# A two-layer encoder trunk on one core: first modulation round by halves of the features, eight PSUM banks in the input projection, another VectorE order, last activation ahead of the next weight parts

### Which function is being tuned?

```python
mod = silu(c) @ ada_w[layer] + ada_b[layer]            # 1024 x 6144: six rows sh_m sc_m g_m sh_f sc_f g_f
h = rms_norm(x, norm_mix_g) * (1 + sc_m) + sh_m
qa, ka, va, qd, kd, vd = split(h @ w_in[layer])        # 1024 x 2304
ya = window_attention(rope(qa), rope(ka), va, sink)    # 8 query heads, 2 key heads
yd = diff_attention(rope(qd), rope(kd), vd, lam, ...)  # 4 heads of two softmax maps
x = x + g_m * (concat(ya, yd) @ w_out[layer])
h = rms_norm(x, norm_ffn_g) * (1 + sc_f) + sh_f
x = x + g_f * (dense SwiGLU, width 3584, in layer 0;  top-2 of 8 experts of that width in layer 1)
```

### What does the change do?

1. **First modulation round by halves.** The four chunks are now (scale, first 512 features), (shift, first), (scale, second), (shift, second), in rows of 2 KB (128x8x512). Each is done by 32 instructions of 128 columns, copied by DVE, transposed once, and its bias is added in columns from `vcols`, so the bias rows need no load of their own here. The weights of the first 1024 projection columns come as four loads of 1 MB, one for each quarter of the features, and `lead_project` accumulates four units at once over these quarters. 18 small float32 products (`keep(18, 2)`, 36 records) stand ahead of the first of them. The negated sines are made ahead of the first round (they wait for the sines), POOL's constants are loaded after it, the other bias rows of layer 0 after input chunk 3 on ACT.
2. **Eight banks.** A unit of the projection waits for the rotation of unit j-8 instead of j-4, in both layers.
3. **VectorE order.** Only the first low part of `out` 0 stands ahead of the last rotation; the second is made in the attention, after the first maxima, in both layers.
4. **Dense block.** `after(b)` writes the high part of the last unit ahead of part 2 of the next block (ACT), and the low part ahead of part 1 (DVE).

```diff
+IN_BANK = [0, 1, 2, 3, 4, 5, 6, 7, 0, 1]
+LEAD = [(s, a) for s in range(2) for a in (1, 0)]
+LEAD_UNITS = [0, 2, 1, 3]
...
+            def lead_round(n):
+                rows, block, cols = lead_block(n)
+                s, a = LEAD[n]
+                dve.wait_ge(ada_used, n + 1)
+                dve.tensor_copy(block, rows).then_inc(mod_ready if n == 3 else lead_mod, 1)
...
+                i = dve.tensor_tensor(modc[:, 0, a, at], cols.rearrange("p (g x) -> p g x", x=32)[:, :, 0],
+                                      vcols[:, b:b + 4], ALU.add)
...
-            mod_round(0, 0)
-            mod_columns(0)
-            turned_copy(0, 0)
-            turned_copy(0, 1)
...
+            negative_sines()
+            lead_round(0)
+            lead_round(1)
+            lead_copy(0)
             low_of("in", 0, 0, 0)
+            lead_low(0)
+            lead_copy(1)
+            lead_low(1)
             low_of("in", 0, 0, 1)
...
+            lead_round(2)
+            low_of("in", 0, 1, 0)
+            lead_round(3)
+            lead_copy(2)
+            lead_copy(3)
+            lead_low(2)
+            lead_low(3)
+            low_of("in", 0, 1, 1)
...
-                    elif c + 1 == IN_CHUNKS:
-                        straight("out", layer, 0)
...
+                rope(layer, 3, 1)
+                low_of("out", layer, 0, 0)
+                rope(layer, 4, 0)
+                rope(layer, 4, 1)
...
                     if j < PAIRS:
                         maxima(layer, j)
+                    if j == 0:
+                        low_of("out", layer, 0, 1)
...
                     gated(b, nu - 1)
+                    turned(b, nu - 1, False)
                     part(b + 1, 1)
-                    turned(b, nu - 1, False)
                     part(b + 1, 2)
...
+            def lead_chunk(n):
...
+                for kk in range(KD):
+                    for g in range(4):
+                        at = kk * 512 + g * P
+                        mm = pe.matmul(rows[32 * g:32 * g + 32, :], c_rep[:, kk, :], W[:, slot, at:at + P],
+                                       start=(kk == 0), stop=(kk == KD - 1))
...
-                    if j >= 4 and 0 in ks:
-                        pe.wait_ge(rope_done, 2 * IN_CHUNKS * layer + j - 3)
+                    if j >= 8 and 0 in ks:
+                        pe.wait_ge(rope_done, 2 * IN_CHUNKS * layer + j - 7)
...
+            lead_chunk(0)
+            for i in range(TURNS):
+                turn_rows_of(0, i)
+            lead_columns(0)
+            lead_chunk(1)
+            lead_columns(1)
+            keep(18, 2)
+            lead_project(0, IN_ORDER[0:3])
+            lead_chunk(2)
+            lead_project(0, IN_ORDER[3:4])
+            lead_columns(2)
+            lead_project(1, IN_ORDER[0:2])
+            lead_chunk(3)
+            lead_columns(3)
+            lead_project(1, IN_ORDER[2:4])
+            lead_project(2, IN_ORDER[0:4])
+            lead_project(3, IN_ORDER[0:4])
```

More of the change, by code:

```diff
@@ L170, in mixer @@
     def mixer(layer, at):
-        for c in range(IN_CHUNKS):
+        for c in range(IN_CHUNKS) if layer else range(2, IN_CHUNKS):
             put(("in", layer, c), (at + c) % RING, ("split", IN_BASE[layer] + 2 * c + 2))
@@ L179, in plan_ring @@
     for n in range(ADA_FIRST):
-        put(("ada", 0, n), n % RING, ("ada", n + 1))
+        put(("ada", 0, n), n % 2, ("ada", n + 1))
+    for c in range(2):
+        put(("in", 0, c), 2, ("split", 2 * c + 2))
     mixer(0, ADA_FIRST)
@@ L617, in _ @@
                 sp.dma_start(dst, src).then_inc(rows_loaded, 16)
-            ada([(0, n) for n in range(ADA_FIRST)])
+            lead_ada(0)
+            lead_ada(1)
+            lead_columns_in(0, 0)
+            lead_columns_in(0, 1)
+            lead_ada(2)
+            lead_columns_in(1, 0)
+            lead_ada(3)
+            lead_columns_in(1, 1)
             mixer(0)
@@ L689, in _ @@
                 norm(2 * layer)
+                if layer == 0:
+                    pool.wait_ge(cols_ready, 1)
+                    for dst, src in const_loads:
+                        pool.dma_start(dst, src).then_inc(consts_loaded, 16)
                 spread_gate(layer, 0)
@@ L764, in turned_high, with lead_turned_high, lead_high @@
                 act.activation(token_part(hTh, i), src, ACT.Copy).then_inc(tr_hi, 1)
+            def lead_turned_high(p):
+                i = LEAD_UNITS[p]
+                act.wait_ge(tr_copied, p + 1)
+                act.activation(token_part(hTh, i), tmp_part(p), ACT.Copy).then_inc(tr_hi, 1)
+            def lead_high(c, h):
+                q, wslot, hslot, off, n, freed = list(straight_parts("in", 0, c))[h]
+                act.wait_ge(half_loaded if h else w_loaded[2], 16 * c + 16)
+                act.activation(halves(hslot)[0][:, off:off + n], W[:, wslot, off:off + n],
+                               ACT.Copy).then_inc(hi_done, 1)
             def straight_part(kind, layer, c, h):
@@ L1189, in rope @@
                     dve.wait_ge(proj_ps, IN_CHUNKS * layer + c + 1)
+                elif layer == 0 and c == 0:
+                    dve.wait_ge(lead_ps, 1)
                 else:
@@ L1760, in ada_chunk, with keep, lead_columns, lead_project @@
                 mm.then_inc(ada_used, 1)
+            def keep(n, bank):
+                for _ in range(n):
+                    pe.matmul(ps[:, bank, 0:P], ident[:], ident[:], start=True, stop=True)
+            def lead_chunk(n):
+                s, a = LEAD[n]
+                slot, _, loaded = plan[("ada", 0, n)]
+                pe.wait_ge(w_loaded[slot], loaded)
+                if s and a:
+                    pe.wait_ge(tr_copied, 2)
+                rows = lead_block(n)[0]
+                for kk in range(KD):
[3 more added lines that the diff above has]
+                                       start=(kk == 0), stop=(kk == KD - 1))
+                mm.then_inc(ada_used, 1)
+            def lead_columns(n):
+                rows, block, cols = lead_block(n)
+                if n == 3:
+                    pe.wait_ge(mod_ready, 1)
+                else:
+                    pe.wait_ge(lead_mod, n + 1)
+                pe.transpose(cols, block, ident[:]).then_inc(cols_ps if n == 3 else lead_turned, 1)
+            def lead_project(q, units):
+                hslot = q // 2
+                off = (q % 2) * PART
+                hi, lo = (h[:, off:off + PART].rearrange("p (k n) -> p k n", k=2) for h in halves(hslot))
+                wait_part(q)
+                for c, t in units:
+                    pe.wait_ge(tr_lo, 2 * (q // 2) + t + 1)
+                    tok, cols = slice(t * P, t * P + P), slice(512 * c, 512 * c + 512)
+                    for kk in range(2):
+                        k = 2 * q + kk
+                        mm = three(ps[:, IN_ORDER.index((c, t)), :], hTh[:, k, tok], hTl[:, k, tok],
+                                   hi[:, kk, cols], lo[:, kk, cols], k == 0, k == KD - 1)
+                    if (c, t) == (1, 1):
+                        mm.then_inc(parts_used, 1)
+                    elif q == 3:
+                        mm.then_inc(lead_ps if t else proj_ps, 1)
             def mod_columns(n):
```

153 lines of the change are left out of this document (99 added, 54 removed).

### What did one profiled run look like?

One profiled execution on the slowest core, in us unless ns is written; L12 is line 12 of the kernel. 1 busy time (PEld: TensorE's weight loads), 2 busy tenths in 40 slices (PEclk: granted clock), 3 DMA queues, 4 the chain that ended last, 5 costly groups with the idle time before them and its releaser, 6 DMA issues.

```text
span 1665.2 us, 20363 instructions
## 1 busy us (share of the span) xinstructions
PE 1603.7 (96%) x7751; PEld 1295.8 (78%) x7752; DVE 1286.3 (77%) x927; ACT 1018.3 (61%) x748; POOL 47.7 (3%) x74
## 2 busy tenths in 40 slices
PE   3999999999999999999999999999999999999998
PEld 1767878886766888888888888888888888888886
DVE  2866654444876688988888898898888888988887
ACT  1445443333436367777777767767768677677774
POOL 1001000000002010000000000000000000000002
PEclk8899999999999999999999999999999999999999
DMA  9778495546569379999999999999999999999994
GB/s 361 236 281 305 168 396 212 196 151 252 179 259 370 154 280 405 381 380 384 388 379 381 377 381 388 377 383 378 384 371 389 375 381 384 378 382 387 378 383 163
DMA packets 162128, 546.92 MB, mean 328 GB/s; under 512 B 10122, under 2 KB 12226, under 8 KB 155938
## 3 DMA queue, kind: packets, MB, share of 16 engines
q1 hardware_dynamic: 154706, 528.01, 83.4%
q10 hardware_dynamic: 4992, 11.59, 2.0%
q0 software_dynamic: 2384, 6.70, 1.3%
HBM read 528.43 MB, written 15.73 MB: 327 GB/s over the span
## 4 chain that ended last, share of the span: by engine, by line
PE 82%; DVE 7%; DMA 6%; issue 2%; ACT 2%; POOL 0%; SPq 0%; DVEq 0%; POOLq 0%; ACTq 0%
PE ps L1785 25%; PE ps L1787 25%; PE ps L1786 25%; DMA weights<-in_ada_w_dram 3%; DVE weights_lo L1073 3%; PE ps L1757 2%; DMA weights<-in_ffn_w_up_dram 2%; DVE raw_lo L1401 2%; PE ps L2087 2%; ACT raw_hi L888 1%; DVE tmp L1176 1%; DMA raw<-in_moe_w_down_dram 1%; PE ps L1866 1%; PE ps L1839 1%; PE ps L1851 0%
## 5 line engine op out<-in xcount | busy, mean ns | idle before, releaser
L1401 DVE TENSOR_TENSOR raw_lo<-raw,raw_hi 128x4096 fp32r<-128x4096 f32 x188 | 830.8, 4425 | 135.2 <-ACT raw_hi L888 132.6
L888 ACT ACTIVATE raw_hi<-raw 128x4096 fp32r<-128x4096 f32 x188 | 683.4, 3635 | 211.6 <-PE ps L1787 198.7
L1785 PE MATMUL ps<-raw_hi,hT_hi 128*128 128x512 f32 x1008 | 395.7, 393 | 2.0 <-DVE hT_lo L1616 1.3
L1787 PE MATMUL ps<-raw_hi,hT_lo 128*128 128x512 f32 x1008 | 392.6, 389 | 0.0
L1786 PE MATMUL ps<-raw_lo,hT_hi 128*128 128x512 f32 x1008 | 392.2, 389 | 0.0
L1785 PEld LDWEIGHTS ps<-raw_hi,hT_hi 128*128 128x128 f32 x1008 | 189.3, 188 | 40.8 <-DVE hT_lo L1616 1.5
L1787 PEld LDWEIGHTS ps<-raw_hi,hT_lo 128*128 128x128 f32 x1008 | 189.2, 188 | 39.7
L1786 PEld LDWEIGHTS ps<-raw_lo,hT_hi 128*128 128x128 f32 x1008 | 189.4, 188 | 38.2
L1785 PE MATMUL ps<-raw_hi,m_actT_hi 128*128 128x512 f32 x504 | 197.0, 391 | 0.0
L1787 PE MATMUL ps<-raw_hi,m_actT_lo 128*128 128x512 f32 x504 | 196.4, 390 | 0.0
L1786 PE MATMUL ps<-raw_lo,m_actT_hi 128*128 128x512 f32 x504 | 196.1, 389 | 0.0
(11 more groups left out here) (224 smaller groups left out, 1310.5 us busy)
## 6 DMA issues: line engine op xcount, KB each, us to landing
raw<-in_moe_w_gate_dram SPq DMA_DIRECT2D x126, 1024.0 KB, 6.7
raw<-in_moe_w_up_dram SPq DMA_DIRECT2D x126, 1024.0 KB, 8.9
raw<-in_moe_w_down_dram SPq DMA_DIRECT2D x126, 1024.0 KB, 8.0
weights<-in_ada_w_dram SPq DMA_DIRECT2D x24, 2048.0 KB, 9.8
weights<-in_w_in_dram SPq DMA_DIRECT2D x8, 2048.0 KB, 12.4
weights<-in_ffn_w_gate_dram SPq DMA_DIRECT2D x14, 1024.0 KB, 5.8
weights<-in_ffn_w_up_dram SPq DMA_DIRECT2D x14, 1024.0 KB, 8.2
weights<-in_ffn_w_down_dram SPq DMA_DIRECT2D x7, 2048.0 KB, 9.7
```

Of the source, the lines that this page charges most:

```text
L888: act.activation(raw_hi[HIGH_OF[p]][:], raw[RAW_OF[p]][:], ACT.Copy).then_inc(m_hi, 1)
L1401: dve.tensor_tensor(raw_lo[r][:], raw[r][:], raw_hi[h][:].bitcast(F32), ALU.subtract).then_inc(m_lo, 1)
L1785: pe.matmul(dst, stat_hi, hi, start=start, stop=False, skip_group_check=True)
L1787: return pe.matmul(dst, stat_lo, hi, start=False, stop=stop, skip_group_check=True)
```

### How fast was the old version?

| what | value |
|---|---|
| three runs | 1669.21, 1668.7, 1665.11 us; median 1668.7 |
| profiled execution | 1667.07 us, span of its records 1665.2 us |
| granted TensorE clock, mean | 0.991 of full |
| PE busy | 1603.7 us (96%) |
| DVE busy | 1286.3 us (77%) |
| ACT busy | 1018.3 us (61%) |
| bytes moved | 546.92 MB, 328 GB/s mean |

### Did it help?

Run time stayed within half a per cent, down by 0.21%.

The changed kernel takes 1663.13 us (median of 22 runs, 1659.25 to 1667.89), the kernel before on the same chips 1666.77 (22 runs). The ratio is 0.9979, interval 0.9971 to 0.9988: 3.5 us faster. That is less than the 5 us that I had called telling for a few runs; with 22 runs of each the interval leaves 1 out. Forecast was -3.4 us. The profiled execution has a span of 1660.2 us, 5.0 less than before's.

A forecast was written before the change was run, and what follows sets the result against it. Bound: TensorE's chain (82% of the span), with the head waiting on transfers and DVE, attention on its last modulation chunk. Sum -15.2 - 0.7 + 2 x 6.8 + 2 x 1.2 - 3.5 = -3.4 us; forecast 1665, range 1654 to 1677.

The forecast's parts named there:

- Head, -15.2: Start of layer 0 up to its attention: attention starts at 82.5 us instead of 97.70, so 15.2 us won.
- 14.75 - 1.9 + 0.45: Head: first modulation chunk lands at 13.3 us, 1.9 earlier for removed loads, 0.45 later for smaller rows.
- 1.2 us earlier: Head, bound on the DMA rate: at 402 GB/s the fourth modulation chunk lands 1.2 us earlier.
- rival A: Modulation on PE: small products bound by their number, chunk 7.8 us not 1.9, total 1683 (mild 1669); chance 0.18.
- the sum's 1.9: Head: the fourth modulation chunk takes PE 1.9 us, like an old one at full clock.
- Ring, +6.8 twice: Attention, both layers: moved low part delays the third modulation chunk's issue and all transfers behind it, 6.8 us per layer.
- Clock, +1.2 twice: Attention, both layers: PE's longer stop ahead of the last modulation chunk costs clock, 1.2 us each (0 to 1.8).
- Dense, -3.5: Dense block: PE's six waits for the activation's low part, 4.1 us, shrink to 0.1 each; 3.5 us won.
- `v` in layer 1: Layer 1, projection's end: one low part less before `v` shortens PE's wait before the attention, -0.7 us (0 to -1.3).
- Eight banks: Projection: eight banks by themselves change nothing, costed at 0 within 1 us.
- Rival C: Head: `inv` lands late, at 21 us not near 10, delaying the first round; +8 to +10, 1674; chance 0.12.

The follow-up runs named there:

- the first experiment: The changed kernel with only item 3 undone (both low parts ahead of the last rotation again, both layers): 1651.91 us, ratio 0.9917.

### Why was the prediction right, and where it wasn't?

The time came out as forecast, and the two mechanisms that carry the sum (the head's gain, the ring's cost) are there. The closeness is luck: the terms were off by up to 2.8 us each, with both signs, and single runs of the changed kernel spread over 8.6 us.

- **Head, -15.2.** Right in mechanism, 2.7 too large: -12.5. The first chunk landed at 14.6, not 13.3, and the fourth at 39.6, not 37.5; from there to the attention 45.0 us were forecast and 45.5 measured. The mis-sized term is "14.75 - 1.9 + 0.45", 1.3 of the 2.7: I took the removed 0.65 MB off at 350 GB/s and let the new transfer start where the old one had. In the trace the first chunk's queue moves 0.02, 0.05 and 0.22 MB in the us from 5, 6 and 7; before it moved 0.08, 0.29 and 0.33. It starts about a us late, and between 5 and 7 us the engines move 53 GB/s (before: 227). Its issue is 0.46 later behind a fourth row load, and the rest of that late start stays open; issued at 0.8 with no row loads ahead, the same chunk had moved 0.53 MB by 4 us. The constants were not too dear in this term but too cheap: with them back at the start the new chunk lands at 17.20, so they are worth 2.6 us and not 1.1, and the new chunk beside them lands 2.5 us after the old one (14.75), which even had the bias rows beside it. Of these 2.5 us the later issue is 0.5; I had 0.45 for the smaller rows and 0.7 off for the bias rows. Another 0.8 is the rate: the 9.44 MB from the first landing to the fourth's took 25.0 us, 378 GB/s and not 389. (The bound "1.2 us earlier" at 402 GB/s is too large as well; on these bytes it is 0.8.)
- **PE's price of a chunk (rival A).** 64 records in 1.93 to 2.00 us, as forecast; the sum's 1.9 stands, rival A falls. In the trace the starts of these records come in fours: 6 to 7 ns apart within a four, 110 ns from one four to the next (fourth chunk, from 39.65). So the four column groups run side by side with 128 columns too. By the Trainium skill, page "TensorE: Matmul & The Clock Gate", section "Wait — 56ns, not 53.3ns?", starts are never closer than about 25 ns, however small the product. The mean of 1.93/64 = 30 ns agrees with it, the 6 to 7 ns within a four do not: between column groups that floor doesn't hold here. The 62 ns of the same section don't show either: four records would need 248 ns, and a four takes 110.
- **Ring, +6.8 twice.** +6.9 in layer 0, +5.4 in layer 1; issue of the third chunk 10.3 behind the start (95.42 - 85.16), PE's wait 3.3 and 3.2. Three edits in both directions show it as the cause. It costs about 8 us up to the experts, and 10 to 11 in the whole with the lower clock beside it.
- **Clock, +1.2 twice.** Wrong in sign by the two traces: -1.6 twice. Before, the output projection of layer 0 began with six products at the low level; after, the low level comes at the third chunk (3.64 us, while the DMA engines are full), and the output projection starts at full clock (products 0.23 apart from 143.78). With item 3 undone the half clock there is back (0.89 from 130 to 145 us). But the longer stop doesn't simply move the loss. With item 4 alone the stop isn't there and the output projection still starts at full clock (0.23 apart from 148.12); with four banks both are there (the third chunk slow, the output projection's first products 0.43 apart from 144.52). Over all traces and both layers the stretch behind the last chunk is free of the loss 11 times in 12 with item 3, 6 times in 16 without it (in layer 0, from the last chunk to the first dense product, 35.4 to 35.7 us and with the loss 37.0 to 38.6; in layer 1, to the second `tmp_row`, 22.5 and 24.1 to 25.8). So item 3 makes the loss rarer; how, stays open, and a single trace doesn't give its size.
- **Dense, -3.5.** -3.4 in the changed kernel's trace, 1.6 to 3.5 over the traces without item 3; PE's waits for the low part are gone. `v` in layer 1: -0.8, as forecast. Eight banks: 0, as forecast.
- **Left out.** Between the mixer of layer 1 and the first expert product the changed kernel's trace loses 2.1 us to clock (0.83 from 560 to 580 us, before 1.00), and I had no term for it. It isn't the change's: the same stretch is 33.4 us in six of the fourteen traces (before and the first experiment among them), 35.5 in two (after, item 4 alone) and 36.5 to 36.7 in six, and each group has kernels with and without item 3. It differs from trace to trace by chance, as far as these show.
- **Rival C.** `inv` was there in time: DVE's step began at 11.76 with no wait for it (before 21.01); issued at 2.2, it landed 7.0 us later, near the forecast 10.

Sum of the ledger: -12.5 + 6.9 - 1.6 - 4.2 + 5.4 - 1.6 + 2.1 + 0.7 = -4.8, the two profiled spans up to rounding.

### What carries over to other kernels?

When an instruction is moved behind a later step, count what its end releases on other queues, not only what waits on its own engine: the 2.3 us moved off the projection's end won 0.8 to 1.0 and cost 5.4 to 6.9 in each layer, since a ring slot hung on it. A cheap low part that frees a slot belongs ahead of the stage in which the freed slot's load is the last wait. And a load beside a first transfer is priced by the time that its packets take on the engines, not by its bytes: read the queues microsecond by microsecond, not only the landing.

### What did the runs show of the hardware?

The spread of one kernel's runs goes largely with the clock. Over the 22 runs of the changed kernel the mean granted clock went from 0.989 to 0.997 and the time with it: 1667.9 at 0.989 and 0.990, 1660.5 to 1663.1 at 0.995, about 1.1 us for 0.001. The stretches that lose it (behind the attention, ahead of the experts) differ between the traces, also where the kernels have the same code there. So an edit worth 1 or 2 us at such a place can't be read from one pair of traces.

A second queue can cost a large transfer more than its bytes: 0.39 MB of constants beside a 2 MB chunk put its landing off by 2.6 us, at 282 GB/s instead of 399 in that stretch.

Float32 products of 128 columns in four column groups start almost together, 6 to 7 ns apart, and the next four start 110 ns after them (24 records with a full stationary side took 122 ns each).
